# A hybrid decoder layer on eight cores: six gate blocks moved into the last mixer chunks, state rows formed in the prologue, sample attention by 38 products

## The diff under test

It has five parts. (1) Six of the 40 blocks of stage C, those of dm 0 and 1 with T 0 to 2 (`FILL`), are formed in stage B, in chunks 13 to 16, at places written out in `PLACE`: "s" is after `states`, "e" the chunk's end. Their banks come from the mixer's ring; tanh, gated products and sum have one set of temporaries (ftA, ftB, fu, fv). Stage C runs the other 34. (2) So that their weights are there in time, wx is laid out and loaded in six column groups j, the pairs are projected in the order JO = 3, 4, 5, 0, 1, 2, and the first quarter's weights go into the groups of wx that are read last no more, from chunk 11 on; the second quarter is loaded in chunks 13 to 15. (3) The state rows are formed once, in the prologue at n = 6, as 67 rows (3 of the prompt, 64 of the samples); SP stores them ahead of the first gz load and waits for them to land, since gz and yb use the same memory. In the SP loop `load_h0(ci+1)` stands ahead of `load_md(ci+2)`. (4) `samp(2)` uses 38 products. (5) The two cache copies move from stage A to stage D/E, behind the last projection. Elsewhere pairs of semaphores are merged into one, and buffers of D and E sit at other offsets.

```diff
-        wx = abf[:, 2 * O_G:2 * O_G + 12288].rearrange("p (k c) -> p k c", k=8)
+        wx = abf[:, 2 * O_G:2 * O_G + 12288].rearrange("p (j k c) -> p j k c", j=6, k=8)
+        JO = (3, 4, 5, 0, 1, 2)
...
-            kv_out = landed("kv_out", ["nks", "nvs", "nkp", "nvp"] + [(w, l) for l in range(4) for w in ("k", "v")])
...
-                    e.dma_start(out=nks[:, 0:124, :], in_=ck[:, 4:128, :]).then_inc(*kv_out.up("nks"))
-                    e.dma_start(out=nvs[:, 0:124, :], in_=cv[:, 4:128, :]).then_inc(*kv_out.up("nvs"))
...
-                            for which in ("so", "sd"):
-                                wait_bank(pe, which)
-                                ov = bank(which)[:, 0:256].rearrange("p (s g l) -> p s g l", s=16, g=4)
-                                for s_ in range(16):
-                                    for kv in range(2):
-                                        lhs = vpad[0:64, kv, :] if which == "so" else onespad[0:64, kv, :]
-                                        e.matmul(ov[:, s_, :, :], lhsT=lhs, rhs=pnv[:, kv, :, :, s_], start=(kv == 0), stop=False)
-                                    for kv in range(2):
-                                        lhs = vcpad[:, s_, kv, :] if which == "so" else onespad[:, kv, :]
-                                        i = e.matmul(ov[:, s_, :, :], lhsT=lhs, rhs=pcv[:, kv, s_, :, :], start=False, stop=(kv == 1))
-                                i.then_inc(*filled.up(which))
+                            ov = bank("so")[:, 0:256].rearrange("p (s g l) -> p s g l", s=16, g=4)
+                            wait_bank(pe, "so")
+                            for kv in range(2):
+                                e.matmul(ov, lhsT=vpad[0:64, kv, :], rhs=pnv[:, kv, :, :, :].rearrange("p g l s -> p s g l"), start=(kv == 0), stop=False)
+                            for s_ in range(16):
+                                for kv in range(2):
+                                    i = e.matmul(ov[:, s_, :, :], lhsT=vcpad[:, s_, kv, :], rhs=pcv[:, kv, s_, :, :], start=False, stop=(s_ == 15 and kv == 1))
+                            i.then_inc(*filled.up("so"))
+                            ov = bank("sd")[:, 0:256].rearrange("p (s g l) -> p s g l", s=16, g=4)
+                            wait_bank(pe, "sd")
+                            for kv in range(2):
+                                e.matmul(ov, lhsT=onespad[0:64, kv, :], rhs=pnv[:, kv, :, :, :].rearrange("p g l s -> p s g l"), start=(kv == 0), stop=False)
+                            for kv in range(2):
+                                i = e.matmul(bank("sd")[:, 0:256], lhsT=onespad[:, kv, :], rhs=pc[:, kv * 256:(kv + 1) * 256], start=False, stop=(kv == 1))
+                            i.then_inc(*filled.up("sd"))
...
-                    e.dma_start(out=wx, in_=w_in[:, 1792:3328].rearrange("(kc p) n -> p kc n", p=128)).then_inc(*wx_in.up("wx"))
+                    for n, j in enumerate(JO):
+                        e.dma_start(out=wx[:, j], in_=w_in[:, 1792 + j * 256:2048 + j * 256].rearrange("(kc p) n -> p kc n", p=128)).then_inc(*wx_in[n // 3].up(j))
...
+        w_c = [dict(ga=gview(3072, 8, 256), gb=gview(4096, 8, 256), ob=gview(5120, 8, 256), oa=gview(2112, 4, 256))]
+        for o in (0, 3584, 0):
+            w_c.append(dict(ga=kview(o, 8, 256), gb=kview(o + 1024, 8, 256), ob=kview(o + 2048, 8, 256), oa=kview(o + 3072, 4, 256)))
...
+        def gate_product(e, pe, w, dm, T, out):
+
+            qi = dm // 2
+            bs = slice((dm % 2) * 128, (dm % 2 + 1) * 128)
+            c0, n = T * 512, cols_of(T)
+            pe.wait_ge(wc_in[w, qi % 2], 1 if w == "oa" else 0, qi)
+            src = dict(ga=hT, gb=hT, oa=aoT, ob=moT)[w]
+            K = 4 if w == "oa" else 8
+            for kc in range(K):
+                i = e.matmul(out[:, 0:n], lhsT=w_c[qi][w][:, kc, bs], rhs=src[:, kc, c0:c0 + n], start=(kc == 0), stop=(kc == K - 1))
+            return i
+
...
+        FILL = [(0, 0), (1, 0), (0, 1), (1, 1), (0, 2), (1, 2)]
+        PLACE = {(13, "e"): [("ga", 0), ("oa", 0), ("gb", 0), ("ob", 0)], (14, "s"): [("ga", 1), ("oa", 1)], (14, "e"): [("gb", 1), ("ob", 1), ("ga", 2), ("oa", 2)], (15, "s"): [("gb", 2), ("ob", 2)], (15, "e"): [("ga", 3), ("oa", 3), ("gb", 3), ("ob", 3)], (16, "e"): [("ga", 4), ("oa", 4), ("gb", 4), ("ob", 4), ("ga", 5), ("oa", 5), ("gb", 5), ("ob", 5)]}
...
-            rawtm = A.fview(o_xbcs, 1536)
+            rawtm = A.fview(o_ygz, 1536)
+            ftA = A.bview(o_xbcs, 512)
+            ftB = A.bview(o_xbcs + 256, 512)
+            fu = A.fview(o_xbcs + 512, 512)
+            fv = A.fview(o_xbcs + 1024, 512)
...
+                if n == 6:
+                    for k in range(3):
+                        take("rw", k)
...
+                for x in pieces(ci, "s"):
+                    take(*x)
...
+                    sp.wait_ge(raw_kept, 2)
+                    for l in range(1, 4):
+                        e.dma_start(out=ncs[:, l - 1, :], in_=rawtm[3 + l * 16:19 + l * 16, :]).then_inc(*raw_out.up("s", l))
+                    e.dma_start(out=ncp, in_=rawtm[0:3, :]).then_inc(*raw_out.up("p"))
+                    sp.wait_ge(raw_out, "p")
...
                     for ci in PC:
+                        if 1 <= ci < 15:
+                            load_h0(ci + 1)
                         if ci + 2 < 17:
                             load_md(ci + 2)
                         if ci + 2 < 17:
                             load_gz(ci + 2)
                         sp.wait_ge(h0_set, ci, 1)
                         e.dma_start(out=nss[ci].rearrange("(blk q) n -> q blk n", q=128), in_=h0[ci % 2]).then_inc(*h0_out[ci % 2].up(ci))
-                        if 1 <= ci < 15:
-                            load_h0(ci + 1)
-                        if ci == 13:
-                            sp.wait_ge(raw_kept, "rs", 2)
-                            for l in range(1, 4):
-                                e.dma_start(out=ncs[:, l - 1, :], in_=rawtm[l * 16:(l + 1) * 16, :]).then_inc(*raw_out.up("s", l))
                     sp.wait_ge(hout_set, 1)
                     e.dma_start(out=nsp.rearrange("(blk q) n -> q blk n", q=128), in_=hout[0]).then_inc(*nsp_out.up("nsp"))
-                    sp.wait_ge(raw_kept, "rp", 2)
-                    e.dma_start(out=ncp, in_=rawtm[0:3, :]).then_inc(*raw_out.up("p"))
...
+                    def raw_rows():
                         for k in range(3):
-                            wait_bank(pe, which, k)
+                            wait_bank(pe, "rw", k)
                             for kc in range(8):
-                                i = e.matmul(bank(which, k)[0:n, :], lhsT=hT[:, kc, c0:c0 + n], rhs=wx[:, kc, k * 512:(k + 1) * 512],
-                                             start=(kc == 0), stop=(kc == 7))
-                            i.then_inc(*raw_mm.up(which, k))
+                                i = e.matmul(bank("rw", k)[0:67, :].rearrange("p (j c) -> p j c", j=2), lhsT=hT[:, kc, 2045:2112],
+                                             rhs=wx[:, 2 * k:2 * k + 2, kc, :], start=(kc == 0), stop=(kc == 7))
+                            i.then_inc(*raw_mm.up(k))
+
+                    def fill(ci, spot):
+                        for w, n in pieces(ci, spot):
+                            dm, T = FILL[n]
+                            if w == "ob":
+                                pe.wait_ge(m_kept, 4 * T + 3)
+                            wait_bank(pe, w, n)
+                            gate_product(e, pe, w, dm, T, bank(w, n)).then_inc(*f_mm.up(w, n))
 
...
+                        if n == 6:
+                            raw_rows()
...
                             turn_x(ci + 1)
                             states(ci)
+                        fill(ci, "s")
...
-                        if ci == 13:
-                            raw_rows("rs")
                         if ci == 15:
-                            raw_rows("rp")
...
+                        fill(ci, "e")
                         if ci == 16:
                             turn_m(ci)
...
+                    def tanh_fill(ci, spot):
+                        for w, n in pieces(ci, spot):
+                            if w in ("ga", "gb"):
+                                act.wait_ge(f_mm, w, n)
+                                if n:
+                                    act.wait_ge(f_uv, "oa" if w == "ga" else "ob", n - 1)
+                                e.activation(out=ftA if w == "ga" else ftB, in_=bank(w, n)[:, :], func=AF.Tanh, scale=0.5).then_inc(*f_tanh.up(w, n))
...
-                            dve.wait_ge(ac_mm, 4)
+                            dve.wait_ge(raw_out, "p")
...
+                    def gate_fill(ci, spot):
+                        for w, n in pieces(ci, spot):
+                            if w in ("oa", "ob"):
+                                dve.wait_ge(f_mm, w, n)
+                                dve.wait_ge(f_tanh, "ga" if w == "oa" else "gb", n)
+                                if n:
```

(46 more changed lines are left out.)

204 lines of the change are left out of this document (96 added, 108 removed).

## The program it belongs to

```python
h = _rmsnorm(x, norm1)
q, k, v, z, xbc, dt_raw, g_a, g_b = _split(h @ w_in)
a_out = sliding-window attention with sinks (sample group: 128 cached keys + 4 new)
m_out, conv_new, ssm_new = _mamba_branch(z, xbc, dt_raw, conv_prev, ssm_prev, ...)
merged = sigmoid(g_a) * (a_out @ w_oa) + sigmoid(g_b) * (m_out @ w_ob)
x = x + merged @ w_o
x = x + square(relu(_rmsnorm(x, norm2) @ w_up)) @ w_down
```

## Baseline

| | |
|---|---|
| median of 3 runs | 1316.44 us (1315.56 to 1317.98) |
| profiled execution | 1313.27 us |
| its span on the slowest core (core 2) | 1311.7 us; cores 1300.4 to 1311.7 |
| PE busy | 1170.5 us, 89% of the span |
| DVE / ACT / POOL busy | 651.1 / 512.8 / 347.5 us |
| mean granted clock of TensorE, core 2 | 0.964 |

### Profiler output for the unedited kernel

One profiled execution on the slowest core, in us unless ns is written; L12 is line 12 of the kernel. 1 busy time (PEld: TensorE's weight loads), 2 busy tenths in 40 slices (PEclk: granted clock), 3 DMA queues, 4 the chain that ended last, 5 costly groups with the idle time before them and its releaser, 6 DMA issues.

```text
span 1311.7 us, 24275 instructions; the slowest of 8 cores (1300.4 to 1311.7 us)
## 1 busy us (share of the span) xinstructions
PE 1170.5 (89%) x7869; PEld 645.9 (49%) x7978; DVE 651.1 (50%) x1178; ACT 512.8 (39%) x942; POOL 347.5 (26%) x472
## 2 busy tenths in 40 slices
PE   1789898789999886799999989999999999999985
PEld 0445555657777654344444444444444444444432
DVE  2556633378888877222222256243334435343357
ACT  1476524568888873312221245311111111211143
POOL 2217601101111120223322211423333232423342
PEclk9989978999999987799999999999999999999997
DMA  9447903024544466464031083404033140404023
GB/s 213 112 99 91 178 33 88 2 49 90 113 102 99 98 101 130 78 95 57 8 50 49 2 193 105 81 1 65 9 57 46 20 65 1 65 1 65 1 113 153
DMA packets 105935, 97.59 MB, mean 74 GB/s; under 512 B 28435, under 2 KB 87187, under 8 KB 105782
## 3 DMA queue, kind: packets, MB, share of 16 engines
q0 software_dynamic: 56272, 38.31, 22.1%
q1 hardware_dynamic: 49542, 57.73, 14.7%
HBM read 111.72 MB, written 24.43 MB: 104 GB/s over the span
## 4 chain that ended last, share of the span: by engine, by line
PE 53%; issue 2%; DVE 1%; DMA 1%; ACT 1%; POOL 0%; DVEq 0%; POOLq 0%; ACTq 0%; SPq 0%
PE bank L2045 17%; PE bank L2064 17%; PE bank L1986 4%; PE bank L1996 4%; PE bank L2001 4%; PE bank L2027 3%; PE bank L1991 2%; DMA arena<-xin 1%; DVE arena L2202 1%; PE bank L2014 0%; ACT arena L2140 0%; ACT arena L2112 0%; DVE arena L2165 0%; DVE arena L2175 0%; POOL arena L1952 0%
## 5 line engine op out<-in xcount | busy, mean ns | idle before, releaser
L2202 DVE TENSOR_TENSOR arena<-arena,bank 128x512 f32<-128x512 f32 (+1 forms) x272 | 185.7, 687 | 275.3 <-PE bank L2064 273.1
L2045 PE MATMUL bank<-arena 128*128 128x512 bf16 (+1 forms) x1256 | 235.2, 342 | 11.4 <-ACT arena L2112 10.0
L2064 PE MATMUL bank<-arena 128*128 128x512 bf16 (+1 forms) x1065 | 241.8, 382 | 1.4 <-issue 0.2
L2112 ACT ACTIVATE arena<-bank 128x512 bf16<-128x512 f32 (+1 forms) x160 | 83.2, 522 | 353.0 <-PE bank L2045 348.1
L2231 POOL TENSOR_TENSOR arena<-arena 128x512 bf16<-128x512 bf16 (+1 forms) x160 | 141.8, 891 | 281.0 <-ACT arena L2112 280.9
L2045 PEld LDWEIGHTS bank<-arena 128*128 128x128 bf16 x1280 | 108.8, 98 | 134.7 <-issue 14.6
L2064 PEld LDWEIGHTS bank<-arena 128*128 128x128 bf16 (+1 forms) x1088 | 107.1, 99 | 128.9 <-issue 6.7
L1266 PE MATMUL bank<-arena 128*128 128x256 bf16 x768 | 94.0, 277 | 5.5 <-PEq L429 4.1
L1266 PEld LDWEIGHTS bank<-arena 128*128 128x128 bf16 x768 | 75.3, 99 | 15.9 <-issue 5.9
L2238 POOL TENSOR_TENSOR arena<-arena 128x512 bf16<-128x512 f32 (+1 forms) x40 | 42.7, 1076 | 147.9 <-DVE arena L2155 109.7
L1277 PE MATMUL bank<-arena 128*128 128x256 bf16 x384 | 50.1, 272 | 20.6 <-ACT arena L1507 20.6
(11 more groups left out here) (225 smaller groups left out, 1699.8 us busy)
## 6 DMA issues: line engine op xcount, KB each, us to landing
arena<-xin SPq DMA_DIRECT2D x32, 512.0 KB, 5.4
arena<-sssm SPq DMA_DIRECT2D x16, 512.0 KB, 5.5
nss<-arena SPq DMA_DIRECT2D x16, 512.0 KB, 4.0
arena<-w_up POOLq DMA_DIRECT2D x8, 1024.0 KB, 10.6
arena<-w_down POOLq DMA_DIRECT2D x8, 1024.0 KB, 14.6
yout<-arena SPq DMA_DIRECT2D x16, 512.0 KB, 2.7
arena<-w_in POOLq DMA_DIRECT2D x9, 512.0 KB, 9.8
gzd<-arena SPq DMA_DIRECT2D x16, 256.0 KB, 2.5
```

The source lines that it names most:

```text
L2045: i = e.matmul(banks[6 + f % 2][:, 0:n], lhsT=wup[p % 2][:, kc, f * 128:(f + 1) * 128], rhs=hT[:, kc, c0:c0 + n], start=(kc == 0), stop=(k ...
L2064: i = e.matmul(banks[2 + m % 4][0:rows, :], lhsT=upT[k % 2][:, f, j0:j0 + rows], rhs=wdn[p % 2][:, f, half * 512:(half + 1) * 512], start= ...
L2112: e.activation(out=rl[f % 2][:, 0:n], in_=banks[6 + f % 2][:, 0:n], func=AF.Relu).then_inc(*rl_set.up(k, f))
L2202: e.tensor_tensor(out=x1[0:rows, t, hs], in0=x1[0:rows, t, hs], in1=banks[2 + m % 4][0:rows, :], op=ALU.add).then_inc(*x1_add.up(p, t, half))
```

## A guess before measuring

TensorE work was taken as the bound, on the slowest of eight cores. Terms -36.2 - 11.4 + 9.4 = -38.2 us turned 1311.7 + 1.6 into 1275.1, or 1278 us with the median's 3.2; range 1264 to 1294.

## On the chip

The edit saved 2.4% of the run time.

The changed kernel takes **1287.31 us** (median of 4 runs, 1283.33 to 1289.45); the kernel before took 1316.32 us beside it. The ratio is **0.9758, 95% interval 0.9722 to 0.9793**: 29 to 32 us less, inside the range, 9 us above the forecast. In some executions one die is granted a lower clock and the time is some per cent longer; the ratios and medians in this text leave these out.

A forecast was written before the change was run, and what follows sets the result against it.

The forecast's parts named there:

- rival 2: Stage A: PE's stall is no matter of the cache copies, or comes again elsewhere; +6 us, 1284 us; chance 0.10.
- Core 4 becomes the slowest: Stage A: core 4 gains 9.4 us and core 2 14.9, so core 4, at 1300.3 us, sets the time.
- The -11.4 us: Stage A: gain for the slowest of eight cores from fewer sample products, the clock behind them and moved cache copies.
- Samples: Stage A sample attention: 38 products instead of 128 small ones take 3.3 us; -6.8 us, range -5.4 to -8.5.
- The -1.8 us of clock: Stage A: gate matmuls behind the samples take 6.7 us instead of 8.70 as the clock recovers; -1.8 us, 0 to -2.0.
- SyncE's queue: Stage B mixer: SyncE waits out each state store's landing, 16.2 us a turn; segs(14) +7.6 us with prologue, +1 to +12.
- 1 to 2 more because the first gate weights: Stage B mixer: four gate-weight loads now compete with the state stores SyncE waits for, adding 1 to 2 us.
- Rival 4: Mixer: SyncE's new wait becomes the bound outright, with landings of 7.1 us in every chunk; 1319 us; chance 0.03.
- Rival 1: Mixer: the store lands in 3.2 us and SyncE never paces the chunks; about -8 us, 1270 us; chance 0.20.
- The prologue: Start of stage B: state-row products and SyncE's wait for their stores delay the first segment matmuls; +1.5 us, 0 to 3.
- Last chunks and C: Stage B's end: C starts at 557 instead of 547.6, +9.4 us including prologue and mixer; stage C itself -36.2 us.
- rivals 3 and 5: Stage B's tail: 3, fill stretches it, +9 us, 1287, chance 0.15; 5, fill finds no cover, +18, 1296, chance 0.05.

## Review

### Why the prediction was right, and where it was not

**Stage A: right as a mechanism, the size by luck.** Stall and copies belong together (all cores), rival 2 falls. "Core 4 becomes the slowest" failed: the copies held up nearly all cores, B's starts now lie within 3.2 us, and in the profiled execution the cores part in the mixer (segs(14) 281.8 to 290.8 us after B's start). The -11.4 us, worked out from that one core, met the mean of -11.6 all the same. Rival 2 had too high a price besides: with the stall kept, the prediction's own terms put core 2 at 1303.1 us where its sum has the slowest core at 1300.3, which is 2.8 us and not 6, and the run with the copies back measured 2 to 3.

**Samples: right in sum, wrong in both terms.** 3.14 us against 3.3 (10.28 less 3.3 is 7.0, where the prediction writes 6.8). The 32 narrow products took 0.89 us (0.028 each, not 0.080), the four wide ones with the strided operand 0.50 each where 0.108 was said, with a reserve of 1.4 us for all. **The -1.8 us of clock failed:** six of eight cores still take 8.0 to 8.8 us behind the samples.

**SyncE's queue: mechanism right, one term mis-sized.** The step reads "segs(14) starts near 491 instead of 483.40: +7.6 us in all". It measured +18.7 us on core 2, beyond its own bound of +12, and +13.3 in the mean. Up to segs(12) it held: turns of 16.25 us in the mean where 16.2 was said, and +6.6 us on core 2 (242.3 to 248.9 us after B's start; mean +5.2), where prologue and pacing made 6.0. In this too there is luck: nothing of it is the prologue's, and core 2's turns were 16.57 us, for its stores landed in 4.5 us and not in 4.0. What failed is "1 to 2 more because the first gate weights (four loads, formerly after the mixer's last conv) now compete with these stores": the two turns from segs(12) to segs(14) take 41.9 us on core 2, 29.8 before, so +12.1 (mean +8.1). With small weights they take 33.5 (mean 32.7 against 40.0), so 8.4 of the 12.1, and 7.3 of the mean's 8.1, are the weights' against the 1 to 2 said; the rest on core 2 is two more paced turns, of which the kernel before had a short one (14.2). The slow store that the prediction had seen, 10.8 us, was priced as an exception; behind SyncE's new wait such a landing stands ahead of the next md in full. Rival 4 named this but asked for it in every chunk; landings of 7.23 and 10.00 us in two were enough for this miss. Rival 1 (a landing of 3.2 us) fell: the medians of the cores are 3.9 to 4.5 us. By the Trainium skill (DMA: Bandwidth & Descriptors, Anatomy of one DMA) 2.0 us + bytes/436 GB/s is an estimate of 3.2 us for 512 KB; the section fits it to transfers that GpSimd issues, while these are SyncE's; the lone nsp store agrees with it, the 16 do not. Of the signs, turns near 16.2 us came and VectorE never waited for sssm; PE's waits for md, expected every time from the fourth chunk on, begin at segs(4) to segs(7) by core and are missing before segs(11) and segs(12) on cores 2 and 3.

**The prologue** was said to cost 1.5 us; against the kernel before segs(1) did not move (67.5 and 67.6), against a kernel without the rows it costs 0.9.

**Last chunks and C.** From segs(14) to C 67.9 us where 66 followed from the prediction; C is 37.6 us shorter where 36.2 was said (mean 36.5). Waits in the fill are small (1.14 us for VectorE before the turn of h0), the clock 0.94: rivals 3 and 5 fall. (Rival 3's price does not follow from its words: half of 36.2 us at half speed adds 18, not 9.) PE stands 3.28 us ahead of C, where 2 were set aside for the end of B. In the mean of the cores the stretch from segs(14) to D gained 3.5 us less than said: up to C it grew from 62.3 to 68.1 us, 5.8 more where the prediction adds 1.8 and core 2 shows 3.7. The kernel before was shorter there on the other cores, with 0.6 us less idle time of PE and 1.3 us less busy time in the mean than on core 2, whose clock was 0.69 there against up to 0.78. **D** was put at nothing; core 2 lost 4.5 us there (76.4 against 71.9), the mean 0.9:

```profile
737.09 1.29 DVE L2262 SCALAR_TENSOR_TENSOR arena<-bank,arena 128x512 f32<-128x512 f32 x2 [8.43 <-DMA arena<-xin]
```

VectorE waits for a load of x. The copies that now stand behind the last projection are not the reason: with them back in stage A core 3 has the same wait, 8.49 us, and D takes 71.8 us in the mean against 71.9; the kernel before has it with 5.55 us on core 2. What held the load up was not tried.

### What to carry to other kernels

A wait that is put into a queue costs what it waits for, every time round: ask how old the awaited transfer is at that place, and keep it one whole turn old. The move of one line, from ahead of the md copies to behind gz, gave 14 us by the ratios (0.9758 to 0.965). When a transfer that someone waits for gets company, look for the one slow instance in the trace of before and price it in full, on the core where it is worst.

### What had not been expected

Two DRAM-to-DRAM copies of 1 MB held back the instructions of nearly every core, by up to 4.97 us of standing PE. A run of 32 products of 16 columns with one shape takes 0.028 us each, where 128 that alternate between 64 and 128 rows took 0.080. And two products of 256 columns and 64 rows with a strided operand take 1.01 us, two of 128 rows with a plain one 0.23. Rows, operand and order were not varied one at a time, so which of them it is stays open.
